# Expert weight loads in another order: gate and up matrices of slot s+2 ahead of the third matrix of slot s

## The chip, the cores and the metric

The kernel runs on one core of a Trainium2 chip. A core has five engines with queues of their own: TensorE (PE) for matrix products, VectorE (DVE), ScalarE (ACT), GpSimd (POOL) and SyncE (SP), which here issues nearly all loads of weights. Transfers between HBM and the core's memory are carried out by 16 DMA engines. The metric is the time of one execution on the device in microseconds (us), the median of several runs.

## The reference

The reference is two blocks of two layers each over 512 tokens of width 1024, in float32. Nearly all of it is left aside here. What the change touches is the mixture of experts, which stands in both layers of the first block:

```python
g_prob = softmax(tf @ w_group + b_group)          # 4 groups, the best one is taken
e_val, e_idx = lax.top_k(softmax(e_logits), 2)    # two of its 8 experts
combine = jnp.sum(one_hot(expert_id, 32) * weights[..., None], axis=1)
hid = silu(jnp.einsum('td,edf->tef', t, w1)) * jnp.einsum('td,edf->tef', t, w3)
hid = hid * combine[:, :, None]
y = jnp.einsum('tef,efd->td', hid, w2)
```

There are 32 experts. Each has a gate matrix w1 and an up matrix w3 of 1024 x 128 and a third matrix w2 of 128 x 1024: three times 512 KB in float32.

## The kernel before

All engines run programs written out by hand, and semaphores alone tie them together. The tokens are sorted by expert into **slots** of up to 128 rows; there are SLOTS = 40 of them in each of the two layers, and each slot belongs to one expert, whose number stands in SLOT_I. Matrix products are made exact enough by splitting each float32 operand into a high part (WH, W2H, GH, HTH) and a rest (WL, W2L, GL, HTL), and by three products for one.

For slot s the engines do this, with two buffers of everything, chosen by s % 2:

- SP loads w1 and w3 into RAW (line 620, two DMAs of 512 KB) and w2 into W2RAW (line 1753). The expert's number is first loaded from SLOT_I into registers (line 1746).
- POOL gathers the rows of the slot into XG (line 1709), later scatters the result OG (line 1716), and makes W2H from W2RAW (line 1725). Its order is gather(s+2), scatter(s-2), W2H(s), then gather(s+3) and so on, with no way past a wait.
- PE transposes XG (line 1514), multiplies with WH and WL, transposes HID (line 1534), and multiplies with W2H and W2L. In step s its order is rows(s+1), turn(s-1), up(s), down(s-1).
- ACT makes GH(s+1), HTH(s-1), WH(s+1) from RAW (line 1586), HS(s) (the silu) and OG(s-1), in this order.
- DVE makes GL(s+1), HTL(s-1), WL(s+1) (line 1647), HID(s) and W2L(s) (line 1657), in this order.

A RAW buffer is free for slot s+2 once WL(s) is done (semaphore split_ready); a W2RAW buffer is free for slot s+2 once W2L(s) is done (semaphore w2_ready). WL(s) is made in DVE's step s-1 and W2L(s) in its step s. The first load of W2RAW in a layer needs W2L of the layer before only. After the last slot SP waits for the combined rows and goes on to the weights of the next stage. Slots are counted from 0 in each layer.

Of the kernel before, what the change touches and what calls it, by code (L numbers as in the profile page):

```python
# [22 lines left out]
D = 1024  # L23
KD = D // P
# [11 lines left out]
EXPERTS = 32  # L36
# [5 lines left out]
SLOTS = -(-(EXPERTS + (2 * SEQ - EXPERTS) // P) // 4) * 4  # L42
# [186 lines left out]
def build(nc, t, out):  # L229
# [3 lines left out]
    def sem(name):  # L233
        return ctx.enter_context(nc.semaphore(name))

    def sb(name, shape, dt=F32, where=None):
        return (where or ctx).enter_context(nc.sbuf_tensor(name, shape, dt))
# [89 lines left out]
    W2RAW = sb("W2RAW", [P, 2, D], F32, r)  # L327
# [23 lines left out]
    SLOT_I = sb("SLOT_I", [P, SLOTS], I32, r)  # L351
# [259 lines left out]
    def load_unit(sp, first, second, off=0, u=None):  # L611

        if u is None:
            u = sp_unit[0]
            sp_unit[0] += 1
        s = u % 2
        if u >= 2 or not isinstance(off, int):
            sp.wait_ge(split_ready, off + (u - 1))
        for src, dst in (first, second):
            sp.dma_start(dst(RAW[:, s, :]), src).then_inc(landed[s], 16)  # L620
# [18 lines left out]
    def sp_load_all(engine):  # L639
# [54 lines left out]
        sp.wait_ge(bank_ready, plan.b["pool"] + 4)  # L694
        ada(24, 48)
        sp_moe(engine, 0)
        w = t["ssm_w_in"][0]
        gates = w[:, 0:SSM_INNER].rearrange("(k p) (g n) -> p k g n", p=P, n=256)
# [14 lines left out]
        for half in range(2):  # L713
            for i in range(4):
                load_unit(sp, *block_unit(t["ssm_w_out"][0], i * 256, KD, half * KD))
        sp_moe(engine, 1)
        plain(t["ev_w_in_2"][0], 10)
        plain(t["ev_w_out_2"][0], 4)
# [588 lines left out]
    w2_landed = [sem("w2_landed0"), sem("w2_landed1")]  # L1307
# [431 lines left out]
    def sp_moe(engine, layer):  # L1739

        w, sp, u0 = moe_sems, engine.e, plan.u[f"moe{layer}"]
        engine.wait(w["experts"])

        def two_slots(i, first):
            for c in range(2):
                expert = sp.value_load(SLOT_I[0:1, at(i, first + c)], min_val=0, max_val=EXPERTS - 1)
                w1, w3, w2 = (t[n][layer][bass.ds(expert, 1)].rearrange("e d f -> (e d) f") for n in ("moe_w1", "moe_w3", "moe_w2"))
                part = lambda m, wm: (wm.rearrange("(p k) n -> p (k n)", k=KD), lambda raw: raw[:, m * D:m * D + D])
                load_unit(sp, part(0, w1), part(1, w3), off=i, u=u0 + first + c)

                if layer or first:
                    sp.wait_ge(w["w2_ready"], i + (SLOTS * layer + first + c - 1))
                sp.dma_start(W2RAW[:, c, :], w2).then_inc(w2_landed[c], 16)

        two_slots(0, 0)
        with sp.Fori(0, SLOTS // 2 - 1) as i:
            two_slots(i * 2, 2)
        sp_unit[0] += SLOTS

        for c in range(2):  # L1760
            engine.wait(y_landed[c], 2 * 32)
# [8 lines left out]
    def at(expr, n, size=1):  # L1770

        return slice(n, n + size) if isinstance(expr, int) else bass.ds(expr + n, size)
# [1418 lines left out]
```

## Time and profile before

| | |
|---|---|
| median of 3 runs | 3366.15 us (3365.81 to 3368.3) |
| the profiled execution, its own time | 3368.77 us |
| its span, first to last instruction | 3367.0 us |
| PE busy | 2739.0 us, 81% of the span |
| DVE busy | 1874.3 us, 56% |
| POOL busy | 1568.8 us, 47% |
| ACT busy | 1008.2 us, 30% |
| loads of w1 and w3 (RAW<-in_moe_w) | 160 of 512.0 KB, 5.3 us from issue to landing |
| loads of w2 (W2RAW<-in_moe_w) | 80 of 512.0 KB, 3.7 us |

The profile is of one execution. Its page gives shares of the whole span; the expert stage of layer 0 runs from about 394 to 688 us and that of layer 1 from about 1361 to 1655. The queries of the trace used here are the timeline (each row a start, a duration, the engine, the line and the tiles, and in brackets the idle time before with what ended it), the chain of waits (followed back from the last instruction), the landings of transfers, and sums by stretch. A granted clock of 1.00 is TensorE's full speed.

### The profile page before, as it was taken

To read this page: it belongs to the slowest core of one execution; us is meant where nothing else is said; L and a number is where in the kernel's file an instruction comes from. 1 tells how busy PE (TensorE), PEld (TensorE's weight loads), DVE (VectorE), ACT (ScalarE), POOL (GpSimd) and SP (SyncE) were. 2 spreads that over 40 slices of the span, in tenths; PEclk is the share of its full clock that TensorE was granted. 3 is DMA by queue.
4 is the path that set the end of the run, shared out by engine and by line. 5 is a ranking of instruction groups with operands and counts; after the bars stand their busy time and mean duration, and the time that the engine had idled before them with its cause. 6 is when DMAs were issued, how large, how long until landed. Compare 5 with 4: busy or idle time off the path is not lost.

```text
span 3367.0 us, 37247 instructions
## 1 busy us (share of the span) xinstructions
PE 2739.0 (81%) x13032; PEld 2139.4 (64%) x13032; DVE 1874.3 (56%) x2180; ACT 1008.2 (30%) x1383; POOL 1568.8 (47%) x950
## 2 busy tenths in 40 slices
PE   5887788849898868788679889998874569899887
PEld 3755577727665545677558356887653457688765
DVE  7787677765878733677646454441047961444112
ACT  2031365623333311466322213330012220333011
POOL 5411355534434333355446026665566726566554
PEclk8878699969998978799889689999887879999998
DMA  8644277732222210677512002332420003233221
GB/s 291 229 165 160 94 266 260 250 104 82 88 81 79 71 45 6 232 266 254 196 60 88 13 26 75 100 100 77 98 63 13 1 1 88 69 93 100 78 78 50
DMA packets 314781, 377.76 MB, mean 112 GB/s; under 512 B 49802, under 2 KB 257438, under 8 KB 314566
## 3 DMA queue, kind: packets, MB, share of 16 engines
q1 hardware_dynamic: 259168, 329.29, 30.3%
q10 hardware_dynamic: 31782, 25.71, 2.6%
q0 software_dynamic: 23744, 21.59, 2.0%
q8 instruction: 56, 0.92, 0.1%
q14 instruction: 31, 0.25, 0.0%
HBM read 395.26 MB, written 50.94 MB: 133 GB/s over the span
## 4 chain that ended last, share of the span: by engine, by line
PE 58%; DVE 22%; issue 7%; DMA 7%; ACT 3%; SPq 1%; ACTq 1%; POOL 1%; DVEq 0%; POOLq 0%
PE PAIR L484 14%; PE PAIR L485 14%; PE PAIR L486 14%; DMA RAW<-in_moe_w 3%; PE BANK L902 3%; DVE DECAY L2003 2%; PE BANK L484 2%; PE BANK L1156 1%; PE BANK L485 1%; PE BANK L486 1%; DVE ADA_SUM L577 1%; PE PAIR L1514 1%; DVE ADA_SUM L575 1%; DVE RSTD L968 1%; ACT WH L1586 1%
## 5 line engine op out<-in xcount | busy, mean ns | idle before, releaser
L484 PE MATMUL PAIR<-HH,WH 128*128 128x512 f32 x1792 | 717.0, 400 | 112.9 <-POOL HL L954 30.3
L485 PE MATMUL PAIR<-HL,WH 128*128 128x512 f32 x1792 | 707.9, 395 | 0.0
L486 PE MATMUL PAIR<-HH,WL 128*128 128x512 f32 x1792 | 706.8, 394 | 0.0
L760 POOL TENSOR_TENSOR WL<-RAW,WH 128x2048 fp32r<-128x2048 f32 x146 | 697.8, 4779 | 12.2
L757 POOL TENSOR_TENSOR TURN<-ONES 128x1 f32<-128x1 f32 x146 | 33.7, 231 | 1187.3 <-PE PAIR L486 1112.0
L484 PEld LDWEIGHTS PAIR<-HH,WH 128*128 128x128 f32 x1792 | 343.4, 192 | 198.7 <-issue 40.1
L485 PEld LDWEIGHTS PAIR<-HL,WH 128*128 128x128 f32 x1792 | 343.5, 192 | 72.0 <-issue 1.7
L486 PEld LDWEIGHTS PAIR<-HH,WL 128*128 128x128 f32 x1792 | 342.6, 191 | 73.3
L758 POOL TENSOR_SCALAR WH<-RAW 128x2048 fp32r<-128x2048 f32 x146 | 279.5, 1914 | 0.0
L1647 DVE TENSOR_TENSOR WL<-RAW,WH 128x2048 fp32r<-128x2048 f32 x80 | 184.4, 2305 | 140.2 <-ACT WH L1586 139.8
L936 ACT ACTIVATE SQ<-X 128x512 f32<-128x512 f32 x88 | 54.1, 628 | 541.0 <-issue 140.7
L484 PE MATMUL BANK<-WH,GH 128*128 128x256 f32 x640 | 199.3, 311 | 0.0
L1716 POOL DMA_INDIRECT y_scratch<-OG,SCATTER_I x80 | 98.5, 1231 | 214.2 <-ACT OG L1599 198.2
L485 PE MATMUL BANK<-WL,GH 128*128 128x256 f32 x640 | 191.3, 299 | 0.0
L486 PE MATMUL BANK<-WH,GL 128*128 128x256 f32 x640 | 190.8, 298 | 0.0
L1586 ACT ACTIVATE WH<-RAW 128x2048 fp32r<-128x2048 f32 x80 | 153.4, 1918 | 115.1 <-DMA RAW<-in_moe_w 109.8
L2358 DVE SCALAR_TENSOR_TENSOR SQ<-PAIR,COLS,SQ 128x511 f32<-128x511 f32 x88 | 65.9, 749 | 198.3 <-ACT FUP L2340 191.8
L1709 POOL DMA_INDIRECT XG<-htok_scratch,GATHER_I x80 | 116.7, 1459 | 105.4 <-DVE GL L1635 54.5
L484 PE MATMUL PAIR<-FHH,WH 128*128 128x512 f32 x352 | 141.4, 402 | 18.4 <-DVE FHL L2367 18.4
L2373 DVE TENSOR_TENSOR X<-PAIR,X 128x1024 f32 x8 | 9.8, 1224 | 245.2 <-PE PAIR L486 245.2
L485 PE MATMUL PAIR<-FHL,WH 128*128 128x512 f32 x352 | 140.9, 400 | 0.0
L486 PE MATMUL PAIR<-FHH,WL 128*128 128x512 f32 x352 | 140.8, 400 | 0.0
(459 smaller groups left out, 5434.8 us busy)
## 6 DMA issues: line engine op xcount, KB each, us to landing
RAW<-in_moe_w SPq DMA_DIRECT2D x160, 512.0 KB, 5.3
RAW<-in_ffn_w_up SPq DMA_DIRECT2D x88, 512.0 KB, 4.7
W2RAW<-in_moe_w SPq DMA_DIRECT2D x80, 512.0 KB, 3.7
ADA_B<-in_ada_w SPq DMA_DIRECT2D x30, 1024.0 KB, 5.3
RAW<-in_ssm_w_in SPq DMA_DIRECT2D x48, 512.0 KB, 4.7
ADA_A<-in_ada_w SPq DMA_DIRECT2D x18, 1024.0 KB, 6.4
RAW<-in_ffn_w_down SPq DMA_DIRECT2D x32, 512.0 KB, 4.3
RAW<-in_ev_w_in SPq DMA_DIRECT2D x20, 512.0 KB, 4.8
```

The source lines that it names most:

```text
L484: nc.tensor.matmul(o, wh, xh, start=start, stop=False)
L485: nc.tensor.matmul(o, wh, xl, start=False, stop=False)
L486: return nc.tensor.matmul(o, wl, xh, start=False, stop=stop)
L758: pool.tensor_scalar(WH[:, s], RAW[:, s], 1.0, 1.0, ALU.mult, ALU.mult).then_inc(split_hi, 1)
L760: pool.tensor_tensor(WL[:, s], RAW[:, s], WH[:, s].bitcast(F32), ALU.subtract).then_inc(split_ready, 1)
L902: ins = nc.tensor.matmul(bank[:], ONES[:], SQ[:, k % 2, :], start=k == 0, stop=k == KD - 1)
L1586: act.e.activation(WH[:, u % 2], RAW[:, u % 2], ACT.Copy).then_inc(split_hi, 1)
L1647: dve.e.tensor_tensor(WL[:, u % 2], RAW[:, u % 2], WH[:, u % 2].bitcast(F32), ALU.subtract).then_inc(split_ready, 1)
L1709: pool.e.indirect_dma_start(XG[:, s % 2, :], None, htok_dram, bass.IndirectOffsetOnAxis(ap=GATHER_I[:, s:s + 1], axis=0), bounds_check=SEQ ...
L1716: pool.e.indirect_dma_start(y_dram, bass.IndirectOffsetOnAxis(ap=SCATTER_I[:, s:s + 1], axis=0), OG[:, s % 2, :], None, bounds_check=2 * S ...
L2003: dve.e.tensor_tensor(DECAY[:, hd % 2, :], DECAY[:, hd % 2, :], CBM[:], ALU.mult).then_inc(w["masked"], 1)
L2358: ins = dve.e.scalar_tensor_tensor(acc, pair[:, m, :SEQ - sh], wc, acc, ALU.mult, ALU.add)
```

## The change

The two_slots helper, which issued RAW(s) and then W2RAW(s) slot by slot, is replaced by up(s) and down(s). SP now issues RAW(0), RAW(1), RAW(2), W2RAW(0), RAW(3), W2RAW(1), and then RAW(s+2), W2RAW(s) up to RAW(39), W2RAW(37), and at last W2RAW(38) and W2RAW(39). The waits stay those of the buffers. The expert's number is loaded once for each helper, so twice a slot. No other engine's program changes.

```diff
-        def two_slots(i, first):
-            for c in range(2):
-                expert = sp.value_load(SLOT_I[0:1, at(i, first + c)], min_val=0, max_val=EXPERTS - 1)
-                w1, w3, w2 = (t[n][layer][bass.ds(expert, 1)].rearrange("e d f -> (e d) f") for n in ("moe_w1", "moe_w3", "moe_w2"))
-                part = lambda m, wm: (wm.rearrange("(p k) n -> p (k n)", k=KD), lambda raw: raw[:, m * D:m * D + D])
-                load_unit(sp, part(0, w1), part(1, w3), off=i, u=u0 + first + c)
-
-                if layer or first:
-                    sp.wait_ge(w["w2_ready"], i + (SLOTS * layer + first + c - 1))
-                sp.dma_start(W2RAW[:, c, :], w2).then_inc(w2_landed[c], 16)
-
-        two_slots(0, 0)
-        with sp.Fori(0, SLOTS // 2 - 1) as i:
-            two_slots(i * 2, 2)
+        def weights_of(i, s, *names):
+            expert = sp.value_load(SLOT_I[0:1, at(i, s)], min_val=0, max_val=EXPERTS - 1)
+            return [t[n][layer][bass.ds(expert, 1)].rearrange("e d f -> (e d) f") for n in names]
+
+        def up(i, s):
+            w1, w3 = weights_of(i, s, "moe_w1", "moe_w3")
+            part = lambda m, wm: (wm.rearrange("(p k) n -> p (k n)", k=KD), lambda raw: raw[:, m * D:m * D + D])
+            load_unit(sp, part(0, w1), part(1, w3), off=i, u=u0 + s)
+
+        def down(i, s):
+            w2, = weights_of(i, s, "moe_w2")
+
+            if layer or s >= 2:
+                sp.wait_ge(w["w2_ready"], i + (SLOTS * layer + s - 1))
+            sp.dma_start(W2RAW[:, s % 2, :], w2).then_inc(w2_landed[s % 2], 16)
+
+        up(0, 0)
+        up(0, 1)
+        for s in range(2):
+            up(0, s + 2)
+            down(0, s)
+        with sp.Fori(0, SLOTS // 2 - 2) as n:
+            i = n * 2
+            for s in (2, 3):
+                up(i, s + 2)
+                down(i, s)
+        down(0, SLOTS - 2)
+        down(0, SLOTS - 1)
         sp_unit[0] += SLOTS
```

SP's queue before, the second half of its loop over the slots. The ISA row of line 620 is the wait for the free RAW buffer, and TENSOR_LOAD loads the expert's number.

```order
L1746 TENSOR_LOAD SLOT_I
L1746 ISA x2
L618 REGISTER_ALU
L620 ISA [waits split_ready]
L620 DMA RAW<-in_moe_w1 128x1024
L620 DMA RAW<-in_moe_w3 128x1024
L1753 DMA W2RAW<-in_moe_w2 128x1024 [waits moe_w2_ready]
```

The same queue after, again one slot of the loop; RAW is that of slot s+2 and W2RAW that of slot s.

```order
L1745 TENSOR_LOAD SLOT_I
L1745 ISA x2
L618 REGISTER_ALU
L620 ISA [waits split_ready]
L620 DMA RAW<-in_moe_w1 128x1024
L620 DMA RAW<-in_moe_w3 128x1024
L1745 ISA
L1745 TENSOR_LOAD SLOT_I
L1745 ISA x2
L1758 ISA [waits moe_w2_ready]
L1758 DMA W2RAW<-in_moe_w2 128x1024
```

Before, the wait for W2L stood between one slot's RAW loads and the next one's; now W2RAW stands behind RAW loads of a slot two places on, and a second load of an expert's number stands between them.

POOL's queue inside the stage, the same before and after: each row waits for what is in brackets, pair_evacuated being the semaphores of DVE's GL (0) and ACT's OG (1), w2_landed that of W2RAW.

```order
L1725 TENSOR_SCALAR W2H<-W2RAW 128x1024 [waits w2_landed1,pair_evacuated1]
L1709 DMA XG<-htok_scratch,GATHER_I 128x1024 [waits pair_evacuated0]
L1716 DMA y_scratch<-OG,SCATTER_I 1024x1024 [waits pair_evacuated1]
L1725 TENSOR_SCALAR W2H<-W2RAW 128x1024 [waits w2_landed0,pair_evacuated1]
L1709 DMA XG<-htok_scratch,GATHER_I 128x1024 [waits pair_evacuated0]
```

Nothing moved there: the gather of XG for slot s+3 stands right behind W2H of slot s.

## Rows read from the trace of the kernel before

**Rows 1.** The page, shares of the chain that ended last, by line.

```profile
PE PAIR L484 14%; PE PAIR L485 14%; PE PAIR L486 14%; DMA RAW<-in_moe_w 3%; PE BANK L902 3%; DVE DECAY L2003 2%; PE BANK L484 2%; PE BANK L1156 1%; PE BANK L485 1%; PE BANK L486 1%; DVE ADA_SUM L577 1%; PE PAIR L1514 1%; DVE ADA_SUM L575 1%; DVE RSTD L968 1%; ACT WH L1586 1%
```

**Rows 2.** Windows: length, PE, PEld, DVE, ACT, POOL busy, clock, DMA share, GB/s.

```profile
412.00:672.00 260.00, 216.80 (x1474) 198.31 (x1474) 188.39 (x189) 159.97 (x190) 141.59 (x111) 0.97 0.76 255
1385.00:1652.00 267.00, 226.26 (x1483) 206.47 (x1483) 190.94 (x192) 160.23 (x191) 145.27 (x113) 0.94 0.74 248
```

**Rows 3.** Timeline of SP's queue: start, duration, line, transfer.

```profile
393.99 0.85 SPq L620 DMA_DIRECT2D RAW<-in_moe_w  x2
394.93 0.38 SPq L1753 DMA_DIRECT2D W2RAW<-in_moe_w  x1
...
403.36 0.81 SPq L620 DMA_DIRECT2D RAW<-in_moe_w  x2
415.75 0.33 SPq L1753 DMA_DIRECT2D W2RAW<-in_moe_w  x1
417.01 0.81 SPq L620 DMA_DIRECT2D RAW<-in_moe_w  x2
...
671.49 0.33 SPq L1753 DMA_DIRECT2D W2RAW<-in_moe_w  x1
...
1382.84 0.33 SPq L1753 DMA_DIRECT2D W2RAW<-in_moe_w  x1
...
1639.51 0.33 SPq L1753 DMA_DIRECT2D W2RAW<-in_moe_w  x1
```

**Rows 4.** SP's waits, 412 to 672: total us, times, longest.

```profile
SPq L1753 <- DVE W2L L1657: 177.6, 38, 11.4
```

**Rows 5.** Chain of waits, one turn in layer 0: start, duration, what.

```profile
542.32 0.33 SPq L1753
...
543.57 0.34 SPq L620
...
544.00 6.37 DMA RAW<-in_moe_w
...
550.39 1.93 ACT WH L1586
...
556.00 0.33 SPq L1753
```

**Rows 6.** Timeline of DVE, PE and ACT over the first slots of layer 0.

```profile
400.90 2.29 DVE L1647 TENSOR_TENSOR WL<-RAW,WH 128x2048 fp32r<-128x2048 f32 x1 [6.39 <-ACT WH L1586]
...
412.10 2.29 DVE L1647 TENSOR_TENSOR WL<-RAW,WH 128x2048 fp32r<-128x2048 f32 x1 [0.57 <-ACT WH L1586]
...
413.15 1.07 PE L1514 MATMUL PAIR<-IDENT,XG 128*128 128x128 f32 x8
...
414.26 1.02 ACT L1574 ACTIVATE GH<-PAIR 128x1024 fp32r<-128x1024 f32 x1 [0.61 <-PE PAIR L1514]
...
417.33 2.29 DVE L1647 TENSOR_TENSOR WL<-RAW,WH 128x2048 fp32r<-128x2048 f32 x1 [0.28 <-ACT WH L1586]
...
428.72 1.22 DVE L1657 TENSOR_TENSOR W2L<-W2RAW,W2H 128x1024 fp32r<-128x1024 f32 x1
...
431.63 2.29 DVE L1647 TENSOR_TENSOR WL<-RAW,WH 128x2048 fp32r<-128x2048 f32 x1 [0.36 <-ACT WH L1586]
```

**Rows 7.** Landings: W2RAW of slot 0, then XG from 430 to 665.

```profile
DMA to landing us min/median/max: 5.9/5.9/5.9
...
  PE PAIR L1514: 0.2, 1
...
DMA to landing us min/median/max: 4.9/6.4/8.2
```

**Rows 8.** Groups from 430 to 665, W2H: busy, mean ns, idle before.

```profile
L1725 POOL TENSOR_SCALAR W2H<-W2RAW 128x1024 fp32r<-128x1024 f32 x34 | 39.9, 1174 | 1.0
```

**Rows 9.** Timeline of POOL: two gathers that follow a W2H.

```profile
423.82 1.09 POOL L1709 DMA_INDIRECT XG<-htok_scratch,GATHER_I  x1 [0.19 <-issue]
...
431.85 3.04 POOL L1709 DMA_INDIRECT XG<-htok_scratch,GATHER_I  x1 [1.01 <-DVE GL L1635]
```

## The prediction, made before the changed kernel ran

> **What bounds the kernel now.** I began with the chain of work that ended last on the page: PE's products lead it, and the largest item that is neither PE nor DVE is a transfer, RAW<-in_moe_w [rows 1]. So the expert stage is the only place where this change can act, and the windows of its two passes come next: PE is busy for 217 of 260 us and 226 of 267, at a granted clock of 0.97 and 0.94, and the DMA engines are 0.76 and 0.74 busy [rows 2]. No engine is full, so a ring of waits sets the pace. SyncE's issues give the pace: the W2RAW issue of slot 2 stands at 415.75 and that of slot 39 at 671.49, 37 slots of 6.91 us; in layer 1 it is 1382.84 to 1639.51, 6.94 [rows 3]. I use 6.93.
>
> SyncE's own waits name the ring: it waited 177.6 us in 38 times for W2L of line 1657 and hardly for anything else [rows 4]. One turn of it reads straight off the chain of waits [rows 5]. W2L(s-2) ends, and SyncE issues W2RAW(s) at 542.32. Only then does it load the next expert number and issue RAW(s+1), at 543.57. RAW lands at 550.37. ACT's WH (1.93) and DVE's WL follow, then HID, then W2L(s), and W2RAW(s+2) is issued at 556.00. The turn took 13.7 us and covers two slots: 6.8 a slot, close to the pace. Since two slots take 13.86 on average, and everything but the landing is 1.45 + 0.1 + 4.25 + 1.4 = 7.2, RAW's last half lands 6.7 after RAW's first issue on average, and the whole group of 1.5 MB (W2RAW, then both RAW halves) takes about 1.45 + 6.7 = 8.1.
>
> **What the change does to that ring.** Call T(s) the end of WL(s). RAW(s+2) needs only that, and its expert number is loaded ahead of the wait, so it is issued at T(s) + 0.2 (WL(0) ended at 403.19 [rows 6], RAW(2) was issued at 403.36 [rows 3]). The old ring is gone: T(s) + 0.2 + 6.7 + 4.3 = T(s+2), 5.6 a slot. On its own this would leave PE, 217 us for about 37.6 slots or 5.8 a slot [rows 2], as the bound. The extra register loads (one more expert number per slot, 160 where there were 80) lie on SyncE, some 0.9 us each beside 177.6 / 38 = 4.7 us of waiting a slot [rows 4]: free by themselves, except where one stands between RAW(s+2) and W2RAW(s).
>
> **What is late next.** W2RAW(s) used to be issued at the end of W2L(s-2), 1.5 slots ahead of its use. It is now issued behind RAW(s+2), that is at T(s) + 0.2 + 0.81 (two issues) + 1.1 (the register load, as between 542.65 and 543.57 [rows 5], with its moves) = T(s) + 2.1, and lands last of the group of 1.5 MB. What this group takes has two bounds. At the start of the stage, in this very order, RAW(0) is issued at 393.99 and W2RAW(0) at 394.93 and lands 5.9 later [rows 3, 7]: 6.8 from the first issue. In the running loop the same number of bytes took 8.1, in the other order, with gathers and scatters among them. I take the middle, 7.5, since the loop's traffic stays but the gap inside the group goes. W2RAW(s) lands at T(s) + 7.7, and W2H(s) on POOL (1.17 [rows 8]) is done at B(s) = T(s) + 9.0, with 0.1 for the handover; 8.3 to 9.6 by the two bounds.
>
> Two things are queued behind that wait:
>
> On DVE, W2L(s) stands ahead of GL(s+2), HTL(s) and WL(s+2). W2L(3) began at 428.72 and the WL two places on ended at 433.92, with 0.36 of idleness in it: 4.9 [rows 6]. So T(s+2) is at least B(s) + 0.05 + 4.9 = T(s) + 13.95, which is 6.97 a slot (6.6 to 7.3).
>
> On POOL, which runs in order, the gather of XG(s+3) stands right behind W2H(s) (one began 0.19 after it, at 423.82 [rows 9]). It lands 6.4 later in the middle, 4.9 to 8.2 at the ends [rows 7]. Then PE's eight transposes (1.07, and 0.2 around them), GH on ACT, HTH and WH behind it on ACT, and WL: from GH's start at 414.26 to the end of that WL at 419.62 is 5.35 [rows 6]. So T(s+3) is at least B(s) + 0.2 + 6.4 + 1.25 + 5.35 = B(s) + 13.2 = T(s) + 22.2, which is 7.4 a slot. With B at 8.3 and 9.6 it is 7.15 and 7.6; with the gather 0.6 better or worse as well, 6.95 and 7.8. Before, W2H(3) was over at 430.84 and the gather began at 431.85 [rows 9], 3.2 after T(3) = 428.6; it would now begin at T(3) + 9.2. The 6 us were slack: in the whole stretch PE waited 0.2 us for a gather [rows 7].
>
> **The sum.** At the start of a layer T(0) to T(3) stay: WL(1) ends at 414.39 [rows 6] and RAW(3) goes out at 414.6 where it was 417.01 [rows 3], but ACT's and DVE's order hold WL(3) about where it is, since W2L(1) now waits for a W2RAW(1) issued behind RAW(3): B(1) = 414.6 + 7.5 + 1.3 = 423.4. The gather of slot 4 goes out then, not at 417.6, and T(4) becomes 423.4 + 13.2 = 436.6 where WL(4) ended at 433.9 [rows 6]. So slot 4 costs 2.7, and the 35 slots after it 7.4 - 6.93 = 0.47 each, 16.4. The last two slots have no RAW load ahead of their W2RAW, but nothing is shorter after T(39) than it was. Two layers: 2 x (2.7 + 16.4) = +38. Against the profiled execution (3367.0 span, 3368.77 its time) that is 3406.8; the median of the runs shown, 3366.15, is 2.6 below it: 3404.
>
> **A page against the rows.** The groups measured here took 6.8 and 8.1 for 1.5 MB [rows 3, 5, 7]. The Trainium skill, "DMA: Bandwidth & Descriptors", section "Anatomy of one DMA — SWDGE (gpsimd) path", fits a transfer as about 2.0 us and its bytes at 436 GB/s, which would be 5.6 for the group (it is measured for the other way of issuing, and no row here shows 1.5 MB that fast). By it B would be T(s) + 7.1, the two rings 6.0 and 6.8 a slot, and the time about 11 us lower, 3355; that is the mechanism of the second rival. Its section "Rules for kernel authors" advises to issue a load early and wait late, which supports RAW's place and speaks against W2RAW's new one.
>
> **Rivals.** First, no change: the POOL ring at 6.85 to 7.0 a slot, which takes B at about T(s) + 8 and a gather of 6. For it: the start of the stage shows 6.8 for the group. Against: there the DMA engines had nothing left over from a slot before. Time 3366, within 7.
>
> Second, faster: W2RAW(s) lands before it is missed. The point that decides is B(s) under T(s) + 7.6 with the gather at 6.4 (3 x 6.93 - 13.2 = 7.6), so a group in 6.1 or less. It would come if most of the 8.1 is the gap and the mixing with POOL's transfers; each half is only 0.5 MB, and W2RAW(0) waited behind two of them and beside a third. At 5.8 for the group the pace is 6.83, 70 x 0.1 less: 3359. If the gather quickens by a microsecond too, 6.5 and 70 x 0.43 = 30 less: 3336. The outer end, PE's 5.8 a slot with its handovers, say 6.0, would be 3300, but this needs B at T(s) + 4.8, which no row comes near.
>
> Third, slower than I say: both rings feed each other, since gather, RAW and W2RAW now start within 2 us of one another; with B at 9.6 and the gather at 7 it is 7.8 a slot, 3366 + 2 x (3 + 35 x 0.87) = 3433.
>
> That the change does not do what it says can be left out: SyncE's order shows W2RAW(s) behind RAW(s+2) in the loop, and every W2RAW but the first two of layer 0 keeps its wait.
>
> **Chances.** Slower by the gather and W2L rings, forecast and third rival together 0.62 (the third 0.12 of it); no change 0.17; faster 0.21, of which 0.04 for a time under 3330. A measurement of this kernel tells about 0.2%, 7 us, from no change. The range of eight in ten goes from 3342 to 3440: it takes in the no-change case, most of the faster one, and the third rival.
>
> **What would show it.** In the trace after: the W2RAW issues some 7.4 apart; SyncE waiting for WL of line 1647 (its issue of RAW) and no longer for W2L; POOL's W2H waiting for DMA W2RAW in most slots; DVE's W2L idle before it for W2H; PE's transposes of XG waiting for the gather; ACT's WH no longer waiting for DMA RAW. Wrong would be: W2H not waiting for W2RAW, with which the whole forecast falls; W2RAW landing within 5.5 of RAW's issue; or PE's gaps in the stage gone and the pace at 6.

## The result, and the profile after

The changed kernel takes 3395.07 us (median of three runs, 3392.88 to 3398.27) where the kernel before takes 3366.15: a ratio of 1.0085, 95% interval 1.0062 to 1.0108, so 28.9 us slower. A second sample, run later beside its own runs of the kernel before, gave 3390.31 and 1.0071 [1.0047, 1.0095]. The profiled execution spans 3391.1 us where the one before spans 3367.0.

The chain that ended last, by line, now names two transfers where [rows 1] named one. RAW is no longer among the lines that it lists, and W2RAW and the gather of XG stand there with 4% each:

```profile
PE PAIR L484 13%; PE PAIR L485 13%; PE PAIR L486 13%; DMA XG<-htok_scratch,GATHER_I 4%; DMA W2RAW<-in_moe_w 4%; PE BANK L902 3%; DVE DECAY L2017 2%; DVE WL L1647 2%; PE BANK L1156 1%; DVE ADA_SUM L577 1%; DVE ADA_SUM L575 1%; DVE RSTD L968 1%; PE PAIR L1514 1%; PE BANK L1953 1%; DVE G L2042 1%
```

The windows of the two expert stages (columns as in [rows 2]) show PE less dense and the DMA engines less busy, at clocks that are nearly those of before. So it is neither the clock nor the bytes, but waiting:

```profile
412.00:680.00 268.00, 214.54 (x1448) 193.77 (x1448) 188.85 (x185) 156.40 (x185) 163.73 (x109) 0.96 0.70 247
1400.00:1665.00 265.00, 214.33 (x1421) 193.25 (x1420) 186.92 (x184) 154.13 (x183) 164.39 (x109) 0.94 0.72 251
```

The pace stands in SP's timeline, as in [rows 3]. The first row is RAW(5) and the last two are RAW(39) of layer 0 and the W2RAW issues of its last slots:

```profile
426.91 0.81 SPq L620 DMA_DIRECT2D RAW<-in_moe_w  x2
428.57 0.34 SPq L1758 DMA_DIRECT2D W2RAW<-in_moe_w  x1
...
674.93 0.81 SPq L620 DMA_DIRECT2D RAW<-in_moe_w  x2
676.59 2.03 SPq L1758 DMA_DIRECT2D W2RAW<-in_moe_w  x2
```

That is 248.0 us for 34 slots, 7.29 a slot, and 7.24 in layer 1, where it was 6.93. W2RAW goes out 1.66 after its RAW.

The idle time of the engines between 430 and 680 us, by what ended it (total us, times, longest), says who waits for whom:

```profile
POOL W2H L1725 <- DMA W2RAW<-in_moe_w: 77.2, 33, 3.7
...
ACT GH L1574 <- PE PAIR L1514: 56.8, 27, 4.3
PE PAIR L1514 <- DMA XG<-htok_scratch,GATHER_I: 50.7, 27, 3.5
DVE W2L L1657 <- POOL W2H L1725: 41.1, 34, 2.7
```

W2H waits for its matrix in 33 of 34 slots. PE had waited 0.2 us for a gather in the whole stretch [rows 7], and now waits 50.7. ACT's WH, which had waited for RAW, has no such row any more. One turn of the chain of waits takes three slots where [rows 5] took two:

```profile
553.00 2.30 DVE WL L1647
...
555.46 0.34 SPq L620
...
557.19 5.67 DMA W2RAW<-in_moe_w
...
563.02 0.53 POOL W2H L1725
...
564.23 5.31 DMA XG<-htok_scratch,GATHER_I
...
569.66 1.17 PE PAIR L1514 x8
...
572.04 1.82 ACT WH L1586
573.88 2.30 DVE WL L1647
```

Read from the top: WL(20) ends at 555.30; SyncE issues RAW(22), loads a number and issues W2RAW(20); this lands at 562.86; W2H(20) runs and the gather of XG(23) is issued behind it; PE transposes it, ACT makes HTH and WH, and WL(23) ends at 576.18. That is the POOL ring of the prediction, 20.9 us for three slots here and 22.0 on average.

The whole stage, from the first RAW issue to the end of the last OG, took 294.0 and 293.8 us before and takes 304.9 and 303.1 now: +10.9 and +9.3. The stretch between the two stages, where both kernels do the same, was 672.6 and is 678.7, and what follows was 1712.6 and is 1710.3. The parts add up to the 24.1 us by which the spans differ, to 0.1. In the second sample of the change the two stages took 299.4 and 304.3 us, so a stage repeats to some 5 us from one execution to the next.

### The profile page after: what moved, and what is told of

It is laid out like the page before. It is cut to its first block, busy times and chain, and to the rows that moved or that the text cites. A ratio compares the mean times of both kernels' runs of the same rounds, so it can differ in the third digit from the quotient of the medians.

```text
span 3391.1 us, 37624 instructions
## 1 busy us (share of the span) xinstructions
PE 2740.7 (81%) x13032; PEld 2132.6 (63%) x13032; DVE 1880.9 (55%) x2180; ACT 1007.0 (30%) x1383; POOL 1620.2 (48%) x950
## 4 chain that ended last, share of the span: by engine, by line
PE 53%; DVE 23%; DMA 11%; issue 7%; ACT 3%; POOL 2%; SPq 1%; ACTq 1%; DVEq 0%; POOLq 0%
PE PAIR L484 13%; PE PAIR L485 13%; PE PAIR L486 13%; DMA XG<-htok_scratch,GATHER_I 4%; DMA W2RAW<-in_moe_w 4%; PE BANK L902 3%; DVE DECAY L2017 2%; DVE WL L1647 2%; PE BANK L1156 1%; DVE ADA_SUM L577 1%; DVE ADA_SUM L575 1%; DVE RSTD L968 1%; PE PAIR L1514 1%; PE BANK L1953 1%; DVE G L2042 1%
## 5 line engine op out<-in xcount | busy, mean ns | idle before, releaser
L1514 PE MATMUL PAIR<-IDENT,XG 128*128 128x128 f32 x640 | 101.4, 307 | 125.7 <-DMA XG<-htok_scratch,GATHER_I 120.8
L1725 POOL TENSOR_SCALAR W2H<-W2RAW 128x1024 fp32r<-128x1024 f32 x80 | 111.7, 1396 | 176.5 <-DMA W2RAW<-in_moe_w 168.7
L1709 POOL DMA_INDIRECT XG<-htok_scratch,GATHER_I x80 | 160.2, 2002 | 73.8 <-DVE SCATTER_I L1432 41.4
L1514 PEld LDWEIGHTS PAIR<-IDENT,XG 128*128 128x128 f32 x640 | 85.9, 198 | 153.2 <-issue 134.2
L1657 DVE TENSOR_TENSOR W2L<-W2RAW,W2H 128x1024 fp32r<-128x1024 f32 x80 | 98.0, 1225 | 89.8 <-POOL W2H L1725 89.8
```

What stands on the lines that cost most here:

```text
L1514: ins = nc.tensor.transpose(pair[:, k // 4, (k % 4) * P:(k % 4) * P + P], rows_of(s)[:, :, k], IDENT[:])
L1657: dve.e.tensor_tensor(W2L[:, s % 2], W2RAW[:, s % 2], W2H[:, s % 2].bitcast(F32), ALU.subtract).then_inc(w["w2_ready"], 1)
L1709: pool.e.indirect_dma_start(XG[:, s % 2, :], None, htok_dram, bass.IndirectOffsetOnAxis(ap=GATHER_I[:, s:s + 1], axis=0), bounds_check=SEQ ...
L1725: pool.e.tensor_scalar(W2H[:, s % 2], W2RAW[:, s % 2], 1.0, 1.0, ALU.mult, ALU.mult).then_inc(w["w2_hi"], 1)
```

## Experiments

Times are compared with runs of the kernel before on the same chip; its medians were 3370.71 for the first four kernels, 3367.93 for the next four and 3355.65 for the last four. T(s) is the end of WL(s) and B(s) the end of W2H(s), as in the prediction. Two numbers side by side are those of layer 0 and layer 1. A pace is (T(37) - T(3)) / 34, and a distance the mean over slots 5 to 35. Each comes from one profiled execution of its kernel.

### Is it the gather behind W2H? (e2)

The DMA order is that of the change; POOL issues the gather of XG(s+3) ahead of W2H(s) instead of behind it.

```diff
+        gather(2)
         for s in range(SLOTS):
-            if s + 2 < SLOTS:
-                gather(s + 2)
             if s >= 2:
                 scatter(s - 2)
+            if s + 3 < SLOTS:
+                gather(s + 3)
             weights(s)
```

> SyncE's order as in the changed kernel; on POOL the gather of slot s+3 stands ahead of W2H(s) instead of behind it. My theory (the ring over POOL and the gather sets 7.3 a slot, the ring over W2L on DVE alone 6.9): the first ring is gone, the second stays: W2RAW issues 6.9 apart, 3365 to 3372, and W2H still waits for W2RAW in nearly every slot. Rival (the late W2L alone sets the pace, the gather has slack): no change from the changed kernel, 3392 to 3398. Rival (both matter less than PE): under 3350.

Measured: 3366.32 us, 0.9995 [0.9978, 1.0013], at 6.99 and 6.85 a slot. The loss is gone, though W2RAW lands no sooner and B(s) is even later, T(s) + 9.2 and 8.9 where it was 8.7 and 8.5. What is left (430 to 650 us):

```profile
DVE W2L L1657 <- POOL W2H L1725: 64.7, 32, 3.9
...
POOL XG L1709 <- DVE GL L1635: 29.8, 31, 1.1
POOL W2H L1725 <- DMA W2RAW<-in_moe_w: 8.7, 9, 2.2
...
PE PAIR L1514 <- DMA XG<-htok_scratch,GATHER_I: 2.3, 3, 1.5
```

PE hardly waits for a gather any more, so the ring of 7.3 over the gather is gone, and the loss with it. (W2H takes 1.06 here instead of 1.44, since it no longer begins beside WL; that is 0.4 of the 22 us of that ring's turn.) What sets the remaining 6.9 to 7.0 is not told apart. I had expected W2H to wait for W2RAW in nearly every slot. It did so in 9; in most of the others it came late because the gather, now ahead of it, waits for GL first. e6 below shows that this order by itself closes a ring of 6.8 a slot. The ring over W2RAW and W2L, forecast at 6.97, lies so close to it that e2 does not show it alone.

### Is it the register load ahead of W2RAW? (e3)

Both expert numbers are loaded before RAW's wait, so that W2RAW(s) follows RAW(s+2) at once.

```diff
-                up(i, s + 2)
-                down(i, s)
+                third, pair = number(i, s), number(i, s + 2)
+                up(i, s + 2, pair)
+                down(i, s, third)
```

> As the changed kernel, but both expert numbers of a pair are loaded ahead of the wait for the RAW buffer, so that W2RAW(s) is issued about 1 us sooner behind RAW(s+2). If the group of 1.5 MB is bound by its bytes, as my sum took it (W2RAW lands last of the group, whenever it is issued): at most 0.3 us sooner landing, 3387 to 3395. If instead the issue time sets the landing of W2RAW: 1 us off B(s), 0.33 to 0.5 a slot, 3360 to 3371.

Measured: 3410.31 us, 1.0114 [1.0082, 1.0146], 7.54 and 7.44 a slot. W2RAW was issued at T(s) + 1.2 instead of 1.9, and then took 6.2 until W2H began where it had taken 5.4 and 5.2: W2H begins at T(s) + 7.4 where it began at T(s) + 7.25 and 7.1. The issue came 0.7 sooner and the landing did not. That was the first expectation's reason, and it held: SyncE's issue does not decide when W2RAW lands behind 1 MB of RAW. The time did not: 3410 lies above both ranges. In this profile W2H takes 1.79 and 1.47 where it took 1.47 and 1.41; what it costs to run beside WL stands in the last section. But the interval overlaps that of the change, 1.0062 to 1.0108, so it is not shown that e3 is slower than the change at all.

### Is it one order per stage? (e5, and a second sample of the change)

The old order in layer 0, the new one in layer 1; and the changed kernel again beside it.

```diff
+        if layer == 0:
...
+                for s in (2, 3):
+                    expert = number(i, s)
+                    up(i, s, expert)
+                    down(i, s, expert)
+        else:
...
+                for s in (2, 3):
+                    up(i, s + 2)
+                    down(i, s)
```

> The new order in layer 1 alone, the old one in layer 0. If the loss sits in the expert stages and each stage carries its own: about 10 us in the stage of layer 1, none before it, and 1.003 of the kernel before. If the 6 us that the first profile of the changed kernel shows between the two stages are a consequence of layer 0's stage, they are gone here and the two halves add up only with them: ratio 1.003. If they are something else (the clock, or how SyncE's queue reaches the state space weights), they can stand here too: 1.005.

> The changed kernel itself once more, beside the others of this job: 1.0085 of the kernel before, and its two expert stages 11 and 9 us longer than before, as in its first profile. It is the yardstick of this job; if the ratio falls outside 1.006 to 1.011, the runs of different jobs must not be compared.

Measured: 3375.87 us, 1.0021 [1.0005, 1.0037] for the half change and 1.0071 for the whole. The old-order stage took 290.6 us, the new-order one 302.4, and 672.4 lay between. In the second sample of the whole change the stages took 299.4 and 304.3, with 673.9 between; I had expected them 11 and 9 us longer than before, and they were 5 and 10. So each stage costs what it costs by itself. The stretch between the stages reads 672.4 to 678.9 over the profiles of all kernels here whatever their order (678.8 also with the old order and one load moved, e4), so the 6.1 us it added in the first profile are no part of the change.

### What was the old ring worth? (e4)

The old DMA order, with the number for RAW(s+1) loaded ahead of W2RAW's wait. From W2RAW's issue to RAW's it was 1.25 us in the old ring [rows 5] and is 0.59 here (433.75 to 434.34), where I had counted on 0.4.

```diff
+                pair, third = number(i, s + 1), number(i, s)
+                down(i, s, third)
+                up(i, s + 1, pair)
```

> The kernel before with its DMA order kept; the number of slot s+1 is loaded ahead of the wait of W2RAW(s), not behind it, so that RAW(s+1) follows W2RAW(s) by about 0.4 instead of 1.45 us. My reading of the old ring (W2L, W2RAW's issue, RAW's issue and landing, WH, WL, HID, W2L, two slots a turn): 1 us less in two slots, 0.5 a slot, 3326 to 3332. If the group is bound by its bytes the landing gives half of it back: 3345. If the old ring was not what bounded: 3366.

Measured: 3349.63 us, 0.9938 [0.992, 0.9956], 6.77 and 6.78 a slot, 21 us faster. RAW(s+2) goes out 2.15 and 2.3 after T(s) where it was 2.8, and takes 0.2 to 0.4 longer to land, so the bytes give part of it back again, as the second value of the expectation had it. An edit of SyncE's queue in this place moves the time, so the old ring, W2L to W2RAW to number to RAW, did set the pace before.

### RAW one slot ahead instead of two (e1, twice, and e8)

If the prediction's reason is right, the loss comes from the place of W2RAW and not from RAW's, and a place between the old and the new one should gain. Here RAW(s+1) goes ahead of W2RAW(s).

```diff
-                up(i, s + 2)
+                up(i, s + 1)
                 down(i, s)
```

> SyncE's order is RAW(s+1), W2RAW(s), one slot ahead instead of two; all else as in the changed kernel. My theory (the changed kernel loses because W2RAW(s) stands behind RAW(s+2), which waits for WL(s), and because the next gather stands behind W2H(s) on POOL): W2RAW(s) is issued some 7 us sooner, right after RAW(s+1), and still no RAW load waits for W2L. Every ring is then under 5.7 a slot and PE's 5.8 with its handovers bounds: about 6.0 to 6.2 a slot, 55 to 70 us under the kernel before, 3296 to 3311. Rival (any reordering only moves the load on the DMA engines, which set the pace at about 7): 3366 or more. Rival (two number loads per slot on SyncE cost): 3360 to 3400.

Measured: 3334.25 us, 0.9892 [0.9863, 0.9921], 6.69 and 6.52 a slot: 36 us faster, half to two thirds of what I expected. RAW still waits for WL alone, and W2RAW(s) goes out 4.8 us before T(s) instead of 1.9 behind it. Part of the rest went into the same ring, one slot longer. Its turns in the chain of waits:

```profile
504.76 6.68 DMA W2RAW<-in_moe_w
511.61 2.76 POOL W2H L1725
...
514.93 8.98 DMA XG<-htok_scratch,GATHER_I
...
524.04 1.54 PE PAIR L1514 x8
...
526.80 1.81 ACT WH L1586
528.63 2.37 DVE WL L1647
...
532.72 8.29 DMA W2RAW<-in_moe_w
541.17 2.60 POOL W2H L1725
```

I had the terms at their old sizes. In these turns the gather takes 9.0, W2RAW 6.7 and 8.3 and W2H 2.8 and 2.6, but a chain of waits picks slow turns. Over all slots W2H takes 1.36 and 1.21 here, less than in the changed kernel. W2RAW lands 7.2 and 7.1 after its issue in the mean (stretches of 430 to 650 and 1400 to 1600 us, of the transfers whose landing the trace has in full), where it took 5.2 and 5.1 in the changed kernel. That makes 8.9 from the first issue for the group of 1.5 MB, where it was 6.9 counted in the same way. The ring does not close in every slot either: from 430 to 650 us W2H waited for W2RAW in 13 slots and PE for the gather in 12. What holds the others at 6.6 is not taken apart. The window shows denser DMA traffic than before (0.79, 271 GB/s against 0.76, 255 [rows 2]):

```profile
430.00:660.00 230.00, 201.79 (x1347) 182.95 (x1345) 177.60 (x174) 145.78 (x173) 153.80 (x102) 0.95 0.79 271
```

> e1 itself once more, as the yardstick of this job: 0.989 of the kernel before, slots 6.6 apart. The next two runs are compared with it.

> e1 with both expert numbers of a pair loaded ahead of RAW's wait, so that W2RAW(s) follows RAW(s+1) 0.7 us sooner. e3 showed that an earlier issue behind RAW does not land W2RAW earlier. If that holds: the same as e1, ratio 0.986 to 0.992. If the issue time counts here, where W2RAW has only one slot's lead: 0.7 us in a ring of four slots, 0.17 a slot, 13 us less, 0.985.

Measured: 3330.33 us, 0.9928 [0.9908, 0.9947], and with both numbers loaded ahead 3330.17, 0.9922 [0.9902, 0.9942]: the same. W2RAW was issued 0.3 to 0.4 sooner here, not the 0.7 I had written. The paces of these two profiles are 6.44 and 6.43, and 6.45 and 6.57.

### Does gather-first help where W2RAW is early? (e6, e7)

POOL's order of e2, in e1's DMA order and in the old one.

> SyncE's order of e1 (RAW(s+1), W2RAW(s)), and POOL's gather of slot s+3 ahead of W2H(s). In e1 the slots were 6.6 apart, and its chain of waits ran T(s-1), W2RAW(s), W2H(s), gather(s+3), T(s+3): about 26.5 us for four slots. If that is e1's bound, taking the gather out of it leaves PE and the gather's own ring (GL, gather, transposes, GH, GL, 11 to 12 us for two slots): 6.0 to 6.2 a slot, some 30 us below e1, ratio to the kernel before 0.979 to 0.985. Rival (e1 is already bound by PE and the DMA engines): the same as e1, 0.989.

> The kernel before, with the gather of slot s+3 ahead of W2H(s) on POOL, as in e2. My reading: in the kernel before the gather had slack and the ring over W2L and the RAW load set the pace, so nothing changes: ratio 0.998 to 1.002. If the gather was near the bound there too (one gather of 8 us stands in the chain of layer 1): 0.99 to 0.996, and then e2's gain over the changed kernel is only this general one.

Measured: e6 3356.67 us, 0.9963 [0.995, 0.9976], 6.82 and 6.79 a slot; e7 3403.13 us, 1.0106 [1.0078, 1.0133], 7.34 and 7.38. Both missed: I had taken the reorder on POOL as free. It is not, since the gather overwrites XG and so waits for GL on DVE, and W2H now stands behind that wait. In e6 this closes a ring that holds no transfer at all, one slot a turn; its chain of waits goes round in it (a turn of 7.3, where the mean is 6.8):

```profile
500.68 1.23 DVE GL L1635
...
502.67 2.51 POOL XG L1709
...
505.75 1.07 POOL W2H L1725
506.85 0.05 DVE W2L L1657
...
507.99 1.23 DVE GL L1635
```

In e7, B(s) moves from T(s) + 2.9 and 3.4 to T(s) + 6.6 and 6.4, and it also shows WL and W2H on top of each other (last section). What makes it half a microsecond a slot slower than e6 was not taken apart. e2's gain came in spite of this cost, which makes the case for the gather ring stronger. It does not give the ring's exact price.

### W2H off POOL (e9, e10)

ACT makes W2H behind HS, and POOL only gathers and scatters. Nothing can then hold the gather back but GL and OG. e9 has e1's DMA order, e10 the old one.

```diff
+        def down_weights(e, s):
+            act.e.wait_ge(w2_landed[s % 2], turns(e, 16) + 16 * (SLOTS // 2 * layer + s // 2 + 1))
+            act.e.activation(W2H[:, s % 2], W2RAW[:, s % 2], ACT.Copy).then_inc(w["w2_hi"], 1)
...
                 hidden(e, s)
+                down_weights(e, s)
...
                 scatter(s - 2)
-            weights(s)
```

> e1's order of loads, with W2H(s) made by ACT (after HS(s)) instead of POOL: nothing stands ahead of POOL's gathers but their own buffers. Theory (what keeps e1 at 6.6 a slot instead of PE's 5.8 is the gather behind W2H on POOL, and POOL and DVE slowing each other when W2H runs beside WL): 6.0 to 6.2 a slot, ratio 0.977 to 0.981. Rival (ACT, 4.5 us a slot before and 5.5 with W2H, now sets the pace with its waits): 0.989 or more.

> The old order of loads, with W2H(s) made by ACT as in e9. In the kernel before the ring is W2L, W2RAW's and RAW's issue, RAW's landing, WH, WL, HID, W2L, with POOL outside: nothing to gain, and W2H on ACT stands between HS and OG, beside the ring: ratio 0.997 to 1.004. If moving W2H off POOL helps by itself, whatever the order of the loads: under 0.995, and e9's gain must be divided between the two edits.

Measured: e9 3308.45 us, 0.9862 [0.9842, 0.9882], the fastest kernel of the study; e10 3359.45, 1.0011 [0.9997, 1.0025], no change. The move alone is worth nothing, because in the old order W2H never was late. With RAW one slot ahead it is worth 22 us more than e1. The pace is 6.08 and 6.23 a slot, about the 6.0 to 6.2 expected, but 0.977 to 0.981 would have been 17 to 30 us more. The edit does two things at once, and what each is worth was not told apart: the gather no longer stands behind W2H, and W2H no longer runs into WL (WL takes 2.32 in the mean here, 2.39 in e1). In e9 PE is busy 201.7 of 220 us where it was 217 of 260 [rows 2], at 0.99; the gathers take 9.2 and 7.7 in its chain, and in this stretch the DMA engines are busier again:

```profile
430.00:650.00 220.00, 201.74 (x1406) 182.37 (x1404) 181.11 (x181) 185.31 (x217) 92.78 (x70) 0.99 0.81 285
...
508.68 9.21 DMA XG<-htok_scratch,GATHER_I
...
553.36 7.68 DMA XG<-htok_scratch,GATHER_I
```

## Why the prediction was right, and where it was off

The sign holds, and so does the mechanism over the gather; the size was 38 us forecast and 29 measured. The closeness is luck in part: some terms were too long and others too short, and the two stages, where the forecast put all of it, lengthened by 20 us in the profiled execution. Step by step:

- **The old ring goes.** Right. RAW(s+2) is issued 0.17 after T(s) (0.2 forecast), SyncE's wait for W2L, 177.6 us [rows 4], is down to 5.9 us, and it waits for WL at RAW's issue instead (412 to 690 us). e4 bears out that the removed ring set the pace.

```profile
SPq L620 <- DVE WL L1647: 158.1, 37, 7.7
SPq L1758 <- DVE W2L L1657: 5.9, 2, 5.5
```

- **W2RAW(s) becomes late.** Right. It is issued at T(s) + 1.9 (2.1 forecast) and W2H begins at T(s) + 7.25 and 7.1, where the landing was forecast at 7.7 and W2H's start just behind it. The group of 1.5 MB takes about 7.0 from the first issue, nearer to the 6.8 of the stage's start than to my middle of 7.5. W2H itself takes 1.43 on average where I used 1.17. The two errors offset each other in part: B(s) is T(s) + 8.7 and 8.5 (9.0 forecast, 8.3 to 9.6 as bounds). Two readings of the kernel before were off without touching the sum. W2RAW(s) used to go out 7.4 and 7.8 us, 1.1 slots, ahead of W2H(s), not 1.5. And the W2L that begins at 428.72 [rows 6] is W2L(2), right behind WL(3), not W2L(3); the 4.9 from it to the end of WL(4) stays. The estimate of 5.6 us that the Trainium skill's fit ("DMA: Bandwidth & Descriptors", "Anatomy of one DMA — SWDGE (gpsimd) path") gives for this group was not reached: the trace disagrees by 1.4 us, enough to turn the sign as the prediction worked it out.
- **The DVE ring at 6.97.** Not shown. In the changed kernel the longer ring over the gather hides it. e2 runs at 6.99 and 6.85, but W2H waits for W2RAW in only 9 slots there, and e2's own order of POOL closes a ring of 6.8.
- **The POOL ring at 7.4.** Right. Its terms in the trace are B(s) = T(s) + 8.7, 0.17 to the gather, 7.8 from there to GH (7.65 forecast) and 5.3 to the end of the next WL (5.35 forecast): 22.0 for three slots and 21.7 in layer 1, where 22.2 was forecast. Such distances add up even where there is slack between them; that nothing else sets the pace shows in the waits, W2H for its matrix in 33 slots and PE for the gather in 27, and in e2. The pace read from the issues is 7.29 and 7.24.
- **The start of a layer, 2.7 us.** Wrong: it costs nothing. WL(4) ended at 433.78, and before at 433.92. I gave the group in W2RAW(1)'s place 7.5 as in the loop and had B(1) at 423.4. The group took 6.6 there, and W2H(1) ended at 421.9, 7.8 after T(1). The gather behind it then took 6.4 to GH (422.08 to 428.45) and not 7.65, so that slot 4 came no later than before:

```profile
420.87 1.04 POOL L1725 TENSOR_SCALAR W2H<-W2RAW 128x1024 fp32r<-128x1024 f32 x1 [5.84 <-DMA W2RAW<-in_moe_w]
422.08 2.03 POOL L1709 DMA_INDIRECT XG<-htok_scratch,GATHER_I  x1 [0.17 <-issue]
```

What was mis-sized is therefore the start of a layer and the 0.47 a slot. From T(4) to T(39) the kernel before takes 243.4 and 244.3 us and the changed one 256.0 and 253.9: 12.7 and 9.7 more for 35 slots, 0.32 a slot, where 16.4 was forecast for each. The start gives 0.2 and 0.4 back instead of costing 2.7, and the tail of layer 0 gives back 1.5. The stages lengthened by 20 us together, against 38, and the remaining 4 of the spans' 24 come from outside them. The medians differ by 29 and 22 us in the two samples, and I can't split that further.

- **The rivals.** No change would have taken a ring at 6.85 to 7.0: that is e2, not this kernel. The faster one wanted the group in 6.1 or less, and it took 7.0. The third had the two rings feed each other to 7.8 a slot; the gather took 7.8 to GH on average, 0.15 over the forecast, so next to nothing of it shows. Slow gathers came elsewhere: in e1 and e9 the slowest took 9.8 and 9.5 us to land, 7.7 in the changed kernel.

## What to carry to other kernels

A load that waits in a shared queue belongs where its buffer comes free and its use falls due. RAW two slots ahead had its buffer early and put 1 MB in front of a matrix that was needed first; one slot ahead kept both early in most slots and gained 25 to 36 us. Before moving a transfer back, list what stands behind its first waiting instruction on each engine that runs in order: here W2H waited, and a gather that had nothing to do with it waited along.

## What the runs showed of the hardware

**POOL and DVE hold each other up.** These are POOL's and DVE's timelines of the changed kernel around 555 us (start, duration, line, what, idle before):

```profile
553.09 3.10 POOL L1725 TENSOR_SCALAR W2H<-W2RAW 128x1024 fp32r<-128x1024 f32 x1 [1.57 <-DMA W2RAW<-in_moe_w]
556.37 2.05 POOL L1709 DMA_INDIRECT XG<-htok_scratch,GATHER_I  x1 [0.17 <-issue]
...
553.00 2.29 DVE L1647 TENSOR_TENSOR WL<-RAW,WH 128x2048 fp32r<-128x2048 f32 x1 [0.55 <-ACT WH L1586]
...
556.23 1.23 DVE L1657 TENSOR_TENSOR W2L<-W2RAW,W2H 128x1024 fp32r<-128x1024 f32 x1 [0.74 <-POOL W2H L1725]
```

W2H, 1.04 alone, takes 3.10 when it starts 0.09 after WL, and ends 0.9 after it. The gather's instruction, 0.99 to 1.09 in most places where no W2L or WL is under way when it begins, takes 2.05 beside W2L, on average over its 35 places as well (2053 ns). Before, the gather at 431.85 took 3.04 [rows 9] beside the WL that ran from 431.63 to 433.92 [rows 6]. Which of the two begins first matters. In both layers of the kernel before, 16 gathers began 0.15 us or more behind a WL, and each ended 0.94 to 0.97 after that WL. Another 30 began ahead of it or within 0.04 of its start and took 1.09, and WL stayed at 2.29 to 2.36. One of these, POOL's row and DVE's:

```profile
445.08 1.09 POOL L1709 DMA_INDIRECT XG<-htok_scratch,GATHER_I  x1 [0.18 <-issue]
...
445.92 2.29 DVE L1647 TENSOR_TENSOR WL<-RAW,WH 128x2048 fp32r<-128x2048 f32 x1 [1.73 <-ACT WH L1586]
```

So WL holds the gather's instruction up, and hardly the other way round. With W2H it goes the other way too: in e7 WL takes 3.38 with a W2H of 1.07 inside it, and 2.31 without one, so the two times add up:

```profile
529.62 3.38 DVE L1647 TENSOR_TENSOR WL<-RAW,WH 128x2048 fp32r<-128x2048 f32 x1 [1.47 <-ACT WH L1586]
...
538.20 2.31 DVE L1647 TENSOR_TENSOR WL<-RAW,WH 128x2048 fp32r<-128x2048 f32 x1 [2.54 <-ACT WH L1586]
...
529.78 1.07 POOL L1725 TENSOR_SCALAR W2H<-W2RAW 128x1024 fp32r<-128x1024 f32 x1
```

The Trainium skill, "SBUF — State Buffer", section "Who interferes with whom", says that a VectorE instruction with two SBUF inputs and a GpSimd instruction that reads SBUF exclude each other, because they share a read port; the rows of WL and W2H agree (3.38 is 2.31 and 1.07). No run here took the port apart from other causes, so the port itself is argued, not shown. The prediction priced W2H by a stretch in which the two seldom met, which left 0.26 us a slot out; the longer instruction of the gather did not show in the 7.8 us to GH.

**A sooner issue behind 1 MB is no sooner landing.** In e3 the third matrix was issued 0.7 us sooner and W2H began no sooner (T(s) + 7.4); In e8 it was issued 0.3 to 0.4 sooner than in e1 and W2H began no sooner either (T(s) + 3.0 and 3.2 against 3.0 and 3.1), 3330.17 us against 3330.33.

**The gather's transfer spreads with what runs beside it, but not simply with the traffic.** From issue to landing (middle value, with both ends over the two stretches, of the gathers whose landing the trace has in full) it took 6.2 and 6.3 us in the changed kernel, 4.2 to 7.7, with 247 GB/s moving in the window of layer 0. In e1 it took 6.7 and 7.5, 2.2 to 9.8, at 271, and in e9 6.6 and 5.0, 3.0 to 9.5, at 285. The ends moved apart; the middle does not follow the GB/s. Which other transfers start at the same moment was not told apart.
